# Expert layer with 96 places: unsplit fp32 on four 32-column groups, hidden rows turned by VectorE

### Which function is being tuned?

```python
def swiglu(h, w_gate, w_up, w_down):          # w_gate, w_up (1024, 3584), w_down (3584, 1024)
    return (silu(h @ w_gate) * (h @ w_up)) @ w_down

def moe_swiglu(h, w_router, w_gate, w_up, w_down):     # 8 experts
    logits = t @ w_router                               # t: 256 tokens x 1024
    top_val, top_idx = lax.top_k(logits, 2)
    combine = softmax(top_val) placed at top_idx        # 256 x 8
    for e in range(8):
        y = y + combine[:, e:e + 1] * swiglu(t, w_gate[e], w_up[e], w_down[e])
```

### What was edited?

SLOTS becomes 96 (places 96 to 127 repeat places 64 to 95). In `compact_experts` neither panels nor tokens nor hidden rows are split: every product is one plain fp32 matmul of 32 stationary columns, written to one 32-partition group of PSUM. The up products of a step are 24 (8 k x 3 groups of places), the down products 12 (3 groups x 2 k x 2 halves). In each of the eight k rounds one down product runs on the fourth group beside the three up products; the last four down products form a ninth round. ACT and DVE no longer touch the panels. The routing weight is multiplied into the hidden rows, which DVE turns with twelve 32-partition transposes of 2 x 32 columns in a step, instead of two PE transposes, one ACT copy and one DVE subtraction. The down products of a step run up to half a step later than before, and an expert's rows lie in several PSUM groups, which ACT and DVE collect.

```diff
-SLOTS = 128
+SLOTS = 96
@@ TensorE
-                def up(ex, s, first, i):
-                    p = first_of(s) + first // 4
-                    pe.wait_ge(sem("moe_split"), i * 6 + (p + 1))
-                    for k in range(first, first + 4):
...
-                        last = mm3(bank(s % 2), x, w, k == 0, k == KD - 1)
+                def up(ex, s, k):
+                    p = p0 + first_of(s) + k // 4
+                    for g in range(GROUPS):
+                        last = mm(bank(s % 2)[group(g), :], xe(ex)[:, k * P + 32 * g:k * P + 32 * g + 32],
+                                  slot(p, (k % 4) * 512, (k % 4 + 1) * 512), k == 0, k == KD - 1)
+                    return last
...
+                def down(s, unit):
+                    g, k, n = unit
+                    start = s % FSTEP == 0 and (g == 2 or k == 0)
+                    return mm(down_home(g, k, n), hidden_T(s)[:, k, 32 * g:32 * g + 32],
+                              slot(p0 + first_of(s + 1) + 2 - (s == STEPS - 1) * 2, k * D + n * 512, k * D + (n + 1) * 512),
+                              start, True, True)
                 def step(ex, f, i=0):
...
-                    up(ex, s, 0, i)
+                    here(first_of(s), i)
+                    for k in range(4):
+                        if s > 1:
+                            last = down(s - 2, IN_SPARE[5 + k])
+                            if k == 3:
+                                last.then_inc(DONE, 1)
+                        last = up(ex, s, k)
+                    last.then_inc(DONE, 1)
...
+                    here(first_of(s) + 1, i)
                     if s:
-                        turn(s - 1, i)
+                        here(first_of(s) + 2, i)
+                        pe.wait_ge(sem("moe_hidden_laid"), i * 2 + s)
...
+                    for k in range(4, KD):
+                        if s:
+                            last = down(s - 1, IN_SPARE[k - 4])
...
+                        last = up(ex, s, k)
+                    last.then_inc(DONE, 1)
+                    if s:
...
+                        for unit in BESIDE:
+                            down(s - 1, unit)
+                        last = down(s - 1, IN_SPARE[EARLY])
@@ VectorE
+                def turn(s):
+                    src = hb[s % 2].rearrange("p (k b n) -> p k b n", k=2, b=4)
+                    for g in range(GROUPS):
+                        for b in range(4):
+                            last = V.transpose(hidden_T(s)[group(b), :, 32 * g:32 * g + 32], src[group(g), :, b, :])
+                    last.then_inc(sem("moe_hidden_laid"), 1)
...
-                    V.tensor_tensor(hb[s % 2], sg[s % 2], bank(s % 2)[:, 256:512], ALU.mult) \
-                        .then_inc(sem("moe_hidden"), 1)
+                    V.scalar_tensor_tensor(hb[s % 2], sg[s % 2], slot_weight[0:SLOTS, ex:ex + 1],
+                                           bank(s % 2)[0:SLOTS, 256:512], ALU.mult, ALU.mult) \
+                        .then_inc(sem("moe_hidden"), 1)
+                    dve.wait_ge(sem("moe_hidden"), i * 2 + (s + 1))
+                    turn(s)
```

More of the change, by code:

```diff
@@ L122, in constants @@
     c[:, K_EPS] = EPS
-    c[:, K_IOTA:K_IOTA + P] = j
+    c[:, K_IOTA:K_IOTA + P] = np.where(j < SLOTS, j, j - 32)
     return c
@@ L206, in two_blocks @@
         h_low = over("h_low", at_yT, KD * S, KD * S)
-        xe_parts = over("xe_parts", at_hT, 0, 4 * KD * P)
-        M_high = over("M_high", at_proj, 0, RING * PW)
         hid_high = over("hid_high", at_arena, 2048, 1024)
@@ L253, in two_blocks, with xe @@
         MEAN_BANK = (0, 7)
[L256 to L263, removed]
+        def xe(ex):
+            return hT[:, (ex % 3) * 1024:(ex % 3 + 1) * 1024]
         def xe_half(t, half):
@@ L271, in gathered, with group, down_home, hidden_T @@
             return ps[:, 6:8, :].rearrange("p b (c e n) -> p (b c) e n", c=2, e=2)[:, :, ex % 2, :]
-        def moe_high(p, a, b):
-            s = p % RING
-            return M_high[:, s * PW + a:s * PW + b]
         STEPS = E * FSTEP
+        GROUPS = SLOTS // 32
+        SPARE = 3
+        IN_SPARE = ((0, 0, 0), (0, 0, 1), (0, 1, 0), (0, 1, 1), (2, 1, 1), (1, 0, 0), (1, 0, 1), (1, 1, 0), (1, 1, 1))
+        BESIDE = ((2, 0, 0), (2, 1, 0), (2, 0, 1))
+        EARLY = 4
+        def group(g, n=1):
+            return slice(32 * g, 32 * (g + n))
+        def down_home(g, k, n):
+            if g < 2:
+                return bank(4 * g + n)[group(SPARE), :]
+            return {(0, 0): bank(4)[group(0), :], (1, 0): bank(4)[group(1), :],
+                    (0, 1): bank(5)[group(2), :], (1, 1): bank(3)[group(SPARE), :]}[k, n]
+        def hidden_T(s):
+            return arena[:, 2048 + (s % 2) * S:2048 + (s % 2 + 1) * S].rearrange("p (k n) -> p k n", k=2)[:, :, 0:SLOTS]
+        rows_raw = proj[:, 10240:11264]
         def first_of(s):
@@ L963, in compact_experts @@
             def compact_experts(p0):
-                hd = [arena[:, 1024:1280], arena[:, 1536:1792]]
                 def scatter(ex, js):
@@ L980, in gather @@
                     if half:
-                        pe.wait_ge(sem("tokens_split"), ex + 1)
+                        pe.wait_ge(sem("tokens_laid"), ex + 1)
                     else:
@@ L984, in gather @@
                     gather_half(ex // 2, half)
-                def up(ex, s, first, i):
-                    p = first_of(s) + first // 4
-                    pe.wait_ge(sem("moe_split"), i * 6 + (p + 1))
-                    for k in range(first, first + 4):
-                        a = (k % 4) * 512
-                        x = (xe_high(ex)[:, k * P:(k + 1) * P], xe_low(ex)[:, k * P:(k + 1) * P])
-                        w = moe_high(p0 + p, a, a + 512), wide_low(p0 + p, a, a + 512)
-                        last = mm3(bank(s % 2), x, w, k == 0, k == KD - 1)
-                    last.then_inc(DONE, 1)
@@ L996, in turn, with here @@
[L996 to L1014, removed]
+                def here(p, i):
+                    pe.wait_ge(LANDED[(p0 + p) % RING], i * 16 + 16 * ((p0 + p) // RING + 1))
@@ L1020, in step @@
                     if f == 0 and ex % 2 == 0:
-                        pe.wait_ge(sem("tokens_split"), ex + 1)
+                        pe.wait_ge(sem("tokens_laid"), ex + 1)
                     if ex == 0 and f == 1:
                         pe.wait_ge(sem("slot_weights_copied"), 2)
-                    up(ex, s, 0, i)
-                    if s:
-                        turn(s - 1, i)
+                    here(first_of(s), i)
+                    if f == 2 and ex:
+                        pe.wait_ge(sem("rows_copied"), 2 * ex)
@@ new lines, in step @@
+                    for k in range(4):
[5 more added lines that the diff above has]
+                    last.then_inc(DONE, 1)
+                    if f == 2 and ex:
+                        pe.wait_ge(sem("rows_split"), ex)
+                        scatter(ex - 1, (0, 1))
+                    if f == 0 and ex % 2 == 0:
+                        pe.wait_ge(sem("tokens_laid"), ex + 2)
@@ new lines, in step @@
+                    here(first_of(s) + 1, i)
+                    if s:
+                        here(first_of(s) + 2, i)
+                        pe.wait_ge(sem("moe_hidden_laid"), i * 2 + s)
+                    if f == 1 and ex:
+                        pe.wait_ge(sem("rows_copied"), 2 * ex - 1)
+                    ends = (0, FSTEP - 1) if ex == E - 1 else (0,)
+                    for k in range(4, KD):
+                        if s:
+                            last = down(s - 1, IN_SPARE[k - 4])
+                            if k == KD - 1 and f in ends:
+                                last.then_inc(sem("rows_done"), 1)
+                        last = up(ex, s, k)
@@ L1027, in step @@
+                    last.then_inc(DONE, 1)
+                    if s:
+                        if f == 1 and ex:
+                            pe.wait_ge(sem("rows_c_copied"), ex)
+                        for unit in BESIDE:
+                            down(s - 1, unit)
+                        last = down(s - 1, IN_SPARE[EARLY])
+                        if f in ends:
+                            last.then_inc(sem("rows_done"), 1)
                     if f == 2 and ex:
                         scatter(ex - 1, (2, 3))
-                    if f == 0 and ex % 2 == 0:
-                        pe.wait_ge(sem("tokens_split"), ex + 2)
@@ L1031, in step, with last_down @@
[L1031 to L1041, removed]
+                def last_down():
+                    s = STEPS - 1
+                    for k in range(4):
+                        last = down(s - 1, IN_SPARE[5 + k])
+                    last.then_inc(DONE, 1)
+                    here(first_of(STEPS), 0)
+                    pe.wait_ge(sem("moe_hidden_laid"), STEPS)
+                    for n in range(2):
+                        for k in range(2):
+                            last = mm(bank(n)[0:SLOTS, :], hidden_T(s)[:, k, :],
```

(126 more changed lines are left out.)

### What did one profiled run look like?

How to read it: one execution, slowest core, us unless ns; L and a number is a source line. 1 busy time by engine, 2 the same in 40 slices (tenths; PEclk the granted TensorE clock), 3 DMA queues, 4 the chain that set the end, 5 groups by cost and what they waited for, 6 DMA issues and landing times. The chain is left out here.

```text
span 2351.4 us, 33903 instructions
## 1 busy us (share of the span) xinstructions
PE 2264.0 (96%) x13487; PEld 1928.5 (82%) x13487; DVE 1717.1 (73%) x1657; ACT 1341.8 (57%) x1343; POOL 13.1 (1%) x25
## 2 busy tenths in 40 slices
PE   8999999999999999999999999999999999998988
PEld 7899899999989788888888888888886785677956
DVE  5765534347765789888988888898978675866784
ACT  6464433336464577777777777777765223454362
POOL 0000000000000000000000000000001000000000
PEclk9999999999999899999999999999999999999999
DMA  6234566645234499989999999999992221015400
GB/s 263 101 136 174 203 255 263 248 168 214 108 137 150 182 374 358 376 332 373 365 368 347 359 375 358 349 359 374 358 363 109 78 90 54 1 54 113 120 19 19
DMA packets 81794, 531.77 MB, mean 226 GB/s; under 512 B 16935, under 2 KB 17224, under 8 KB 17480
## 3 DMA queue, kind: packets, MB, share of 16 engines
q1 hardware_dynamic: 81528, 528.95, 60.6%
q10 hardware_dynamic: 144, 1.05, 0.1%
HBM read 528.91 MB, written 1.05 MB: 225 GB/s over the span
## 5 line engine op out<-in xcount | busy, mean ns | idle before, releaser
L2433 DVE TENSOR_TENSOR ring_low<-ring,M_high 128x2048 fp32r<-128x2048 f32 x336 | 761.1, 2290 | 105.3 <-ACT M_high L1398 101.6
L1398 ACT ACTIVATE M_high<-ring 128x2048 fp32r<-128x2048 f32 x336 | 634.2, 1913 | 4.2 <-DMA ring<-panels 3.5
L504 PE MATMUL ps<-M_high,xe_parts 128*128 128x512 f32 x1344 | 448.7, 397 | 0.0
L504 PEld LDWEIGHTS ps<-M_high,xe_parts 128*128 128x128 f32 x1344 | 252.3, 188 | 51.9 <-DVE xe_parts L2445 0.2
L504 PE MATMUL ps<-ring_low,xe_parts 128*128 128x512 f32 x672 | 261.9, 390 | 0.0
L504 PE MATMUL ps<-h_parts,ring_low 128*128 128x256 f32 x704 | 200.2, 284 | 0.0
L504 PE MATMUL ps<-h_parts,B_high 128*128 128x256 f32 x1024 | 189.9, 287 | 1.5 <-DVE h_parts L2041 1.3
L2297 DVE TENSOR_TENSOR W_low<-ring,W_high 128x2048 fp32r<-128x2048 f32 x42 | 96.2, 2292 | 126.0 <-ACT W_high L1398 126.0
L1398 ACT ACTIVATE arena<-ps 128x256 f32<-128x256 f32 (+2 forms) x210 | 100.7, 486 | 150.8 <-PE ps L504 130.0
L504 PE MATMUL ps<-M_high,hid_high 128*128 128x512 f32 x448 | 175.9, 393 | 2.6 <-DVE hid_low L2439 2.6
L504 PE MATMUL ps<-M_high,hid_low 128*128 128x512 f32 x448 | 174.4, 389 | 0.0
(11 more groups left out here) (298 smaller groups left out, 4562.4 us busy)
## 6 DMA issues: line engine op xcount, KB each, us to landing
ring<-panels SPq DMA_DIRECT2D x496, 1024.0 KB, 4.8
arena<-rpb SPq DMA_DIRECT2D x32, 64.0 KB, 8.5
cst<-consts SPq DMA_DIRECT2D x1, 1632.0 KB, 12.2
xT<-x SPq DMA_DIRECT2D x1, 1024.0 KB, 5.2
cT<-ctx SPq DMA_DIRECT2D x1, 1024.0 KB, 9.9
arena<-dft SPq DMA_DIRECT2D x1, 1024.0 KB, 15.1
y<-xT ACTq DMA_DIRECT2D x1, 1024.0 KB, 3.9
proj<-w SPq DMA_DIRECT2D x1, 512.0 KB, 8.4
```

The source lines that it names most:

```text
L504: return nc.tensor.matmul(o, w, m, start=start, stop=stop, skip_group_check=skip)
L1398: return nc.scalar.activation(o, i, fn, **kw)
L2433: V.tensor_tensor(wide_low(q, 0, PW), ring[:, (q % RING) * PW:(q % RING + 1) * PW], moe_high(q, 0, PW).bitcast(F32), ALU.subtract).then_in ...
```

### What were the times without the change?

| what | value |
|---|---|
| time, median of 3 (lowest to highest) | 2352.59 us (2351.23 to 2355.78) |
| span of the profiled execution | 2351.4 us |
| granted TensorE clock, mean of the span | 0.990 of 2.4 GHz |
| PE, PEld, DVE, ACT busy, share of the span | 96%, 82%, 73%, 57% |
| read from HBM | 528.91 MB, 225 GB/s over the span |
| first and last up product of the experts start at | 787.7 us, 1757.0 us |

### Faster or slower?

Run time went down by 2.7%.

The changed kernel takes 2290.94 us (median of 4 runs, 2288.9 to 2293.27) against 2354.19 us for the kernel before, measured beside it: a ratio of 0.973, 95% interval 0.9716 to 0.9743, or 63 us less.

A forecast was written before the change was run, and what follows sets the result against it. The prediction took DMA to bound the experts after the change, just above PE: 112 steps at 8.3 us are 930 us against 970, a gain of 40 us, hence 2312 us, eight times in ten between 2292 and 2338.

The forecast's parts named there:

- PE's term: Expert steps on PE: 36 plain fp32 matmuls, four at a time, 7.85 us, plus 0.3 us gathers and scatters: 8.1 us.
- The transfers' term: Expert panel loads: 3.15 MB a step at 374 to 383 GB/s, 8.2 to 8.4 us, the limit just above PE.
- The chain over VectorE: Silu, product and twelve DVE transposes (at most 3.4 us) just fit in five rounds, about 4.3 us, before the next down product.

### Why was the prediction right in direction and too small?

The forecast was 2312 us, a gain of 40 us from a stage limited by the transfers; the gain was 63 us, and 2290.94 us lies just under the range of 2292 to 2338.

*The main cause of the gain.* PE bound the experts before and binds them after, and its undisturbed step (256 hidden columns of an expert, without gathers, scatters or waits) fell from 8.43 to 7.72 us. The step is 36 products either way: before 36 fp32r products (three for each fp32 product) at 0.227 us and two transposes, after 36 plain fp32 products of 0.86 us, four at a time on four column groups. That the groups are what pays was shown by making the three up products of a round one 96-column product: the step took 16.92 us and the kernel 3293.96 us, with no splitting at all. The step's other part is the turning: with the hidden rows turned by PE again the step was 8.18 us and the kernel 2331.99 us, so 41 of the 63 us hang on VectorE's transposes taking their place.

*PE's term: right.* From the rows of other products on 32-column groups (16 records started within 0.7 us) the prediction took four groups to overlap almost fully and came to 7.85 us of products and 0.3 us of gathers and scatters, 8.1 us. Measured were 7.72 us in a step without gathers and scatters and, with the panels only half transferred so that nothing waits for them, 896.9/112 = 8.0 us in the mean. The prediction gave no row for the 0.3 us; that they came out (8.0 - 7.72) was luck. The Trainium skill, page "TensorEngine Tiling (Array Packing)", section "Key Properties", says that different tiles can load weights and multiply in parallel and that changing the tiling mode drains the engine; the trace agrees, with four records started within about 0.02 us and an estimated 0.28 us lost to the two changes in each round of the run with the 96-column product.

*The transfers' term: the step that failed.* The prediction took 374 to 383 GB/s for the limit, hence 8.2 to 8.4 us a step, and set the sum by it: "DMA becomes the limit, just above PE". The transfers ran at 387 GB/s in the changed kernel, where halving the bytes of every panel took only 6.9 us off the stage, and at 419 GB/s when PE's products were cut to half their columns and PE really waited for panels (220 us of 800; the kernel took 2227.61 us in its one run). The limit is 7.5 us a step, below PE. With it the sum would have been PE's own: 112 x 8.1 = 907 us against 969.2, a gain of 62 us, close to the 63 us measured. The figure 383 came from dividing 360 GB/s by the DMA share of 0.94, as if the share grew in step with the rate. It does not: with half panels, whose rows are half as long, the share was 0.59 at 196 GB/s, which would make 332, and with the 96-column product, with full panels, 0.49 at 183, which would make 373; the same engines gave 387 at 0.98 and 419 at 1.01. The figure 374 was the mean of a stretch of 18 us that also holds the next stage's first loads. Taken apart, the same stretch of the kernel before already shows the limit, 196 and 371 GB/s in its first 6 us and then about 420, with a share of 0.96 to 1.01 in all of them (the last two columns are the DMA share and GB/s):

```profile
1757.00:1760.00 3.00, 3.00 (x15) 2.44 (x14) 0.42 (x1) 0.38 (x1) 0.00 (x0) 1.00 0.98 196
1760.00:1763.00 3.00, 1.98 (x10) 1.47 (x9) 0.42 (x1) 0.38 (x1) 0.00 (x0) 1.00 0.96 371
1763.00:1766.00 3.00, 1.44 (x7) 0.88 (x6) 0.93 (x2) 1.65 (x3) 0.00 (x0) 1.00 1.01 421
1766.00:1769.00 3.00, 2.60 (x15) 2.43 (x16) 2.04 (x4) 1.42 (x1) 0.00 (x0) 0.70 1.00 418
```

A share below one beside a busy PE said here that PE set the pace, not how much the DMA had left. The Trainium skill, page "DMA: Bandwidth & Descriptors", section "Measured (HBM→SBUF, 128 partitions, SWDGE, issued from GpSimd)", gives 425 GB/s for a 16 MB transfer of a core alone; the run with half the columns comes within 2% of it at 419, with another issuing engine.

*The chain over VectorE: right, and tighter than it looks.* The prediction bounded twelve transposes by 3.4 us, by the time of another operation, and found that the chain "just fits" into about 4.3 us. They take 2.97 us, and the whole way from the last up product over silu and product 4.23 us of 4.29: with the ninth round of each step, four down products, left out, the kernel took 2266.26 us and PE waited for them 76 times.

*What was given back.* Of the 79.5 us that the undisturbed steps save, 14 us went: 6.9 us to waits for panels (shown by halving them). Of the other 7 us some 4 lie in the steps with gathers and scatters: the two steps at a change of expert took 2.4 us more than two undisturbed ones before (9.88 and 9.35 us) and 2.7 us more with half panels (7.86 and 10.26), seven times, and two steps with gathers 3.9 us more before (10.37 each) and 4.5 us more with half panels (9.96 and 9.97), three times. Changes between column groups and the full array are a likely cause; that was not tried by itself.

### What carries over to other kernels?

The limit of an engine that is not binding can't be read off by dividing its rate by its busy share; bound it from a run, or from a short stretch of the trace, in which it does bind, or give the forecast the range between the two. A product that needs fewer than 128 stationary columns can afford plain fp32 if independent products fill the other column groups, all in the same mode; two full-array transposes amid them cost 0.43 us or more a step here. When such a step gets shorter, look at the chain that must fit under it: here 0.06 us were left, and with a ninth of PE's work left out the median step fell only from 7.75 to 7.66 us, so the next gain on PE needs a shorter turning.

### What did the runs show of the hardware that was not expected?

- The transfers of 1 MB panels reached 419 GB/s on this core where PE waited for them, against 360 GB/s at a share of 0.94 in the experts of the kernel before.
- Four fp32 products of 32 stationary and 512 moving columns, one in each column group, take 0.86 us together; a full-width fp32 product of 512 moving columns takes 0.87 us alone (two records 0.436 us apart).
- A VectorE transpose of 32x64 fp32 takes 235 ns, twelve in a row 2.97 us.
- ScalarE copies of 128x2048, 5.5 us of every 7.75 us step, did not lengthen PE's waits for panels (2.6 us against 2.7).
